# A token's norm factor applied behind PSUM in two feed-forward blocks, with their first tile pairs taken in turn

### Which function is being tuned?

```python
def rmsnorm_2(x, g):
    xf = x.astype(f32)
    y = xf * lax.rsqrt(jnp.mean(xf * xf, axis=-1, keepdims=True) + EPS)
    return (y * g.astype(f32)).astype(x.dtype)

def swiglu_2(x, w_gate, w_up, w_down):
    return (jax.nn.silu(x @ w_gate) * (x @ w_up)) @ w_down

def hybrid_layer(...):
    x = x + 0.5 * swiglu_2(rmsnorm_2(x, norm_ffn1), ffn1_gate, ffn1_up, ffn1_down)
    h = rmsnorm_2(x, norm_mix)
    ...                                  # two attention branches
    x = x + merged @ w_out
    x = x + 0.5 * swiglu_2(rmsnorm_2(x, norm_ffn2), ffn2_gate, ffn2_up, ffn2_down)
```

### Which lines change?

In blocks 6 and 8 (`raw`) the chunks are no longer normed. `u_high` (ScalarE) and `u_low` (VectorE) split `h` times the gain, chunk by chunk as the residual is made. The matmuls of tiles 0 to 3 go pair by pair (tiles 0 and 1 over all chunks, then 2 and 3) and not four together; the matmul that sums the squares follows them, and the eight small matmuls that stood behind it at the two transitions are gone. ScalarE makes the high parts of tiles 4 and 5 ahead of `rstd`. `rstd` goes to SBUF, and VectorE multiplies each gate tile (PSUM to SBUF) and each up tile (PSUM in place) by it; SiLU reads the scaled gate.

```diff
--- before.py
+++ after.py
@@ -79,6 +79,8 @@
         b = {"n": n, "kind": kind, "tok": tok_in, "tok_out": tok_out, "layer": layer, "part": part,
              "t_body": t, "t_out": t + body_tiles[kind], "f": f, "ada": ada.get(n, (0, 0, 0)),
              "np": norms - 2, "up": norms, "rp": sums, "gp": gated, "pc": pieces, "split": tok_out == FULL,
+             "raw": layer is None and kind == "ffn",
+             "vp": sum(len(halves(x["tok"])) for x in out if not x["raw"]), "rn": sum(x["raw"] for x in out),
              "pieces": out_pieces(kind, tok_out)}
         norms += len(halves(tok_in))
         sums += len(halves(tok_out))
@@ -429,6 +431,7 @@
     lat_done = sem("lat_done")
     ln_done, rstd_h_ready, rstd_y_ready = sem("ln_done"), sem("rstd_h_ready"), sem("rstd_y_ready")
     v1_ready, uhi_ready, ulo_ready = sem("v1_ready"), sem("uhi_ready"), sem("ulo_ready")
+    gate_scaled, up_scaled = sem("gate_scaled"), sem("up_scaled")
     silu_ready, g_ready, ghi_ready, gu_ready = sem("silu_ready"), sem("g_ready"), sem("ghi_ready"), sem("gu_ready")
     y_evac, ysq_ready, yacc_ready, yss_ready = sem("y_evac"), sem("ysq_ready"), sem("yacc_ready"), sem("yss_ready")
     sqsum_zero, ymul_ready = sem("sqsum_zero"), sem("ymul_ready")
@@ -472,6 +475,15 @@
     def other(tok):
 
         return slice(0, CTX) if tok == LAT else LAT
+
+    def v_count(b, p, c):
+
+        return 2 * c + p + 1 if b["n"] == 0 else CH * (b["vp"] + p) + c + 1
+
+    def plain_gain(b, c):
+
+        g = COL["norm2"] + b["part"] * CH + c
+        return col[:, g:g + 1]
 
     def shift_of(b, m, c):
         n = MODS * b["layer"] + 3 * b["part"] * CH + c
@@ -720,7 +732,9 @@
 
         def rstd_h(nb, p, tok):
             act.wait_ge(hss_ready, nb["np"] + p + 1)
-            rstd_of(psum[:, RSTD, tok], psum[:, SUMS, tok], 1.0 / D, rstd_h_ready, log=rstd[:, tok])
+            total, kept = psum[:, RSTD, tok], rstd[:, tok]
+            out, log = (kept, total) if nb.get("raw") else (total, kept)
+            rstd_of(out, psum[:, SUMS, tok], 1.0 / D, rstd_h_ready, log=log)
 
         def rstd_y(b, p, tok):
             act.wait_ge(yss_ready, b["gp"] + p + 1)
@@ -728,7 +742,11 @@
 
         def u_high(nb, p, tok, c):
 
-            act.wait_ge(v1_ready, u_count(nb, p, c))
+            if nb["raw"]:
+                act.wait_ge(h_ready, CH * (nb["np"] + p) + c + 1)
+                scalar.activation(u_hi[:, c, tok], h[:, c, tok], ACT.Identity, scale=plain_gain(nb, c)).then_inc(uhi_ready, 1)
+                return
+            act.wait_ge(v1_ready, v_count(nb, p, c))
             if nb["layer"] is None:
                 scalar.activation(u_hi[:, c, tok], v1[:, c % 4, tok], ACT.Copy).then_inc(uhi_ready, 1)
             else:
@@ -781,14 +799,18 @@
                 if b["layer"] is not None:
                     rstd_y(b, p, tok)
                     for c in range(CH):
+                        if nb.get("raw"):
+                            u_high(nb, p, tok, c)
                         square(nb, p, tok, c)
                         if p == 0:
                             at(f"r{c}")
                 if p == 0:
                     at("m")
+                if nb.get("raw"):
+                    heads_to(t0 + 5)
                 rstd_h(nb, p, tok)
                 if nb["n"] < len(BLOCKS):
-                    for c in range(CH):
+                    for c in range(CH if not nb["raw"] else 0):
                         u_high(nb, p, tok, c)
                         if p == 0:
                             at(f"v{c}")
@@ -800,8 +822,12 @@
             for m in range(FCH):
                 gate, up, j = t0 + 2 * m, t0 + 2 * m + 1, m % 2
                 tile_done(gate)
-                act.wait_ge(gu_ready, FCH * f + m + 1)
-                scalar.activation(s_up[:, j, tok], psum[:, pair_bank(m), tok], ACT.Silu).then_inc(silu_ready, 1)
+                if b["raw"]:
+                    act.wait_ge(gate_scaled, FCH * b["rn"] + m + 1)
+                    scalar.activation(s_up[:, j, tok], s_up[:, j, tok], ACT.Silu).then_inc(silu_ready, 1)
+                else:
+                    act.wait_ge(gu_ready, FCH * f + m + 1)
+                    scalar.activation(s_up[:, j, tok], psum[:, pair_bank(m), tok], ACT.Silu).then_inc(silu_ready, 1)
                 refill(gate)
                 tile_done(up)
                 refill(up)
@@ -835,6 +861,8 @@
                         piece_square(b, i)
                     refill(t)
                 if b["layer"] is None:
+                    if nb.get("raw"):
+                        u_high(nb, 0, LAT, j)
                     square(nb, 0, LAT, j)
 
         def mixer(b):
@@ -1017,8 +1045,7 @@
 
         def norm_gain(b, m, c):
             if m is None:
-                g = COL["norm2"] + b["part"] * CH + c
-                return col[:, g:g + 1]
+                return plain_gain(b, c)
             return a_col[:, 3 * m + b["part"], c:c + 1]
 
         def hacc(nb, p, tok, c):
@@ -1044,7 +1071,10 @@
 
             (_, m), = conds({**nb, "tok": tok})
             dve.wait_ge(uhi_ready, u_count(nb, p, c))
-            if nb["layer"] is None:
+            if nb["raw"]:
+                last = vec.scalar_tensor_tensor(out=u_lo[:, c, tok], in0=h[:, c, tok], scalar=plain_gain(nb, c),
+                                                in1=u_hi[:, c, tok].bitcast(F32), op0=ALU.mult, op1=ALU.subtract)
+            elif nb["layer"] is None:
                 last = vec.tensor_tensor(u_lo[:, c, tok], v1[:, c % 4, tok], u_hi[:, c, tok].bitcast(F32), ALU.subtract)
             else:
                 last = vec.scalar_tensor_tensor(out=u_lo[:, c, tok], in0=v1[:, c % 4, tok], scalar=shift_of(nb, m, c),
@@ -1096,10 +1126,16 @@
                         if c >= 2:
                             hacc(nb, p, tok, c - 2)
                         residual_add(b, p, tok, c)
+                        if nb.get("raw") and c:
+                            u_low(nb, p, tok, c - 1)
                         here(f"r{c}")
+                    if nb.get("raw"):
+                        u_low(nb, p, tok, CH - 1)
                     hacc(nb, p, tok, CH - 2)
                 hacc(nb, p, tok, CH - 1)
                 here("m")
+                if nb.get("raw"):
+                    return
                 dve.wait_ge(rstd_h_ready, nb["np"] + p + 1)
                 if nb["n"] == len(BLOCKS):
                     return
@@ -1153,6 +1189,17 @@
                         ada(ada_tile("body", slot), n0 + 2 * m + x, SUMS)
                 if m == 2 * first - 1:
                     ada_finish(n0, n0 + 4 * first)
+                if b["raw"]:
+                    if m == 0:
+                        dve.wait_ge(rstd_h_ready, b["np"] + 1)
+                    dve.wait_ge(tile_used, b["t_body"] + 2 * m + 1)
+                    dve.wait_ge(gu_ready, FCH * f + m - 2 + 1 + PAIR0)
+                    vec.tensor_tensor(s_up[:, j, tok], psum[:, pair_bank(m), tok], rstd[:, tok], ALU.mult)\
+                       .then_inc(gate_scaled, 1)
+                    dve.wait_ge(tile_used, b["t_body"] + 2 * m + 2)
+                    up = psum[:, pair_bank(m) + 1, tok]
+                    vec.tensor_tensor(up, up, rstd[:, tok], ALU.mult).then_inc(up_scaled, 1)
+                    dve.wait_ge(up_scaled, FCH * b["rn"] + m + 1)
                 dve.wait_ge(silu_ready, FCH * f + m + 1)
                 dve.wait_ge(tile_used, b["t_body"] + 2 * m + 2)
                 vec.tensor_tensor(s_up[:, j, tok], s_up[:, j, tok], psum[:, pair_bank(m) + 1, tok], ALU.mult)\
@@ -1174,6 +1221,10 @@
                                              in1=h[:, j, tok], op0=ALU.mult, op1=ALU.add).then_inc(h_ready, 1)
                     if j:
                         hacc(nb, 0, LAT, j - 1)
+                        if nb.get("raw"):
+                            u_low(nb, 0, LAT, j - 1)
+                if nb.get("raw"):
+                    u_low(nb, 0, LAT, CH - 1)
                 return
             vec.memset(sqsum[:, tok], 0.0).then_inc(sqsum_zero, 1)
             dve.wait_ge(sqsum_zero, n + 1)
@@ -1374,9 +1425,9 @@
 
             return BLOCKS[b["n"] + 1]["np"] + p
 
-        def h_sum(nb, p):
-
-            tok = halves(FULL)[p]
+        def h_sum(nb, p, tok=None):
+
+            tok = tok or halves(FULL)[p]
             pe.wait_ge(hacc_ready, (CH - 1) * (nb["np"] + p + 1))
             mm(psum[:, SUMS, tok], ones[:, :], sq_of(CH - 1, tok), start=True, stop=True).then_inc(hss_ready, 1)
 
@@ -1418,6 +1469,14 @@
                 if count:
                     last.then_inc(tile_used, count)
 
+            if before is not None and before["layer"] is None and b["raw"]:
+                for a, e in ((0, 2), (2, 4)):
+                    for k in range(CH):
+                        for t, bank, _ in tiles[a:e]:
+                            last = run(0, t, bank, [k])
+                            if k == CH - 1:
+                                last.then_inc(tile_used, 1)
+                return
```

(8 more changed lines are left out.)

### Where does the old version spend its time?

How to read it: one execution, slowest core, us unless ns; L and a number is a source line. 1 busy time by engine, 2 the same in 40 slices (tenths; PEclk the granted TensorE clock), 3 DMA queues, 4 the chain that set the end, 5 groups by cost and what they waited for, 6 DMA issues and landing times. The chain is left out here.

```text
span 2461.2 us, 35950 instructions
## 1 busy us (share of the span) xinstructions
PE 2343.2 (95%) x14500; PEld 2072.0 (84%) x14500; DVE 1482.9 (60%) x2351; ACT 911.7 (37%) x1461; POOL 1358.7 (55%) x688
## 2 busy tenths in 40 slices
PE   7999998899899999999999998889989999999998
PEld 5887888677688778898788886789989999999998
DVE  8999896666569997969963145563234212564421
ACT  4222224345442222242222234444444444544443
POOL 3565554122235555544554452268868886466986
PEclk9999999999999999999999998999999999999999
DMA  6655452111125554525533322135535564344554
GB/s 272 215 187 184 153 178 75 65 56 61 43 69 219 184 180 161 175 93 195 181 109 92 96 82 69 65 133 181 180 114 204 181 191 146 101 145 148 192 181 135
DMA packets 97364, 350.09 MB, mean 142 GB/s; under 512 B 10928, under 2 KB 10928, under 8 KB 96816
## 3 DMA queue, kind: packets, MB, share of 16 engines
q1 hardware_dynamic: 97200, 347.81, 41.8%
HBM read 346.71 MB, written 1.05 MB: 141 GB/s over the span
## 5 line engine op out<-in xcount | busy, mean ns | idle before, releaser
L656 POOL TENSOR_TENSOR w_lo<-w_raw,w_hi 128x1024 fp32r<-128x1024 f32 (+3 forms) x684 | 1358.5, 2006 | 1085.5 <-ACT w_hi L676 1084.6
L1354 PE MATMUL psum<-u_hi,w_hi 128*128 128x256 f32 (+1 forms) x2912 | 978.3, 336 | 16.6 <-DVE sq L1158 5.1
L1358 PE MATMUL psum<-u_lo,w_hi 128*128 128x256 f32 (+1 forms) x2912 | 951.2, 327 | 3.0 <-DVE u_lo L1050 3.0
L1355 PE MATMUL psum<-u_hi,w_lo 128*128 128x256 f32 (+1 forms) x2912 | 950.0, 326 | 0.0
L676 ACT ACTIVATE w_hi<-w_raw 128x1024 fp32r<-128x1024 f32 (+1 forms) x522 | 533.2, 1032 | 420.1 <-PE psum L1358 347.1
L1354 PEld LDWEIGHTS psum<-u_hi,w_hi 128*128 128x128 f32 x2912 | 558.5, 192 | 97.7 <-DVE sq L1158 24.0
L1358 PEld LDWEIGHTS psum<-u_lo,w_hi 128*128 128x128 f32 x2912 | 557.7, 192 | 51.6 <-DVE u_lo L1050 5.3
L1355 PEld LDWEIGHTS psum<-u_hi,w_lo 128*128 128x128 f32 x2912 | 558.7, 192 | 43.6 <-issue 2.9
L1354 PE MATMUL psum<-gu_hi,w_hi 128*128 128x256 f32 (+1 forms) x1188 | 379.3, 319 | 0.0
L1355 PE MATMUL psum<-gu_hi,w_lo 128*128 128x256 f32 (+1 forms) x1188 | 378.1, 318 | 0.0
L1358 PE MATMUL psum<-gu_lo,w_hi 128*128 128x256 f32 (+1 forms) x1188 | 378.1, 318 | 0.0
(11 more groups left out here) (147 smaller groups left out, 1964.1 us busy)
## 6 DMA issues: line engine op xcount, KB each, us to landing
w_raw<-in_ffn_in SPq DMA_DIRECT2D x264, 512.0 KB, 3.6
w_raw<-in_ffn_out SPq DMA_DIRECT2D x96, 448.0 KB, 3.4
ada_hi<-in_ada_w SPq DMA_DIRECT2D x48, 512.0 KB, 3.6
ada_lo<-in_ada_w SPq DMA_DIRECT2D x48, 512.0 KB, 3.5
w_raw<-in_ffn_out SPq DMA_DIRECT2D x48, 512.0 KB, 3.5
ada_out<-in_ada_w SPq DMA_DIRECT2D x32, 512.0 KB, 4.4
w_raw<-in_b_qkv SPq DMA_DIRECT2D x30, 512.0 KB, 3.5
w_raw<-in_da_in SPq DMA_DIRECT2D x24, 512.0 KB, 3.5
```

The source lines that it names most:

```text
L656: last = pool.tensor_tensor(w_lo[:, slot, w], w_raw[:, slot, w], w_hi[:, slot, w].bitcast(F32), ALU.subtract)
L1354: mm(out, w_hi[:, slot, w], x_hi, start=start and n == 0, stop=False)
L1355: mm(out, w_lo[:, slot, w], x_hi, start=False, stop=False)
L1358: last = mm(out, w_hi[:, slot, w], x_lo, start=False, stop=stop and n == len(ks) - 1)
```

### What were the times without the change?

| what | value |
|---|---|
| time, median of 3 runs | 2464.56 us (2462.93 to 2469.82) |
| profiled execution: time / span | 2463.02 us / 2461.2 us |
| granted TensorE clock, mean | 0.988 |
| busy share of the span | TensorE 95%, VectorE 60%, ScalarE 37%, GpSimd 55% |
| high part of a weight tile (ScalarE, L676) | 522 times, 1032 ns each |
| low part of a weight tile (GpSimd, L656) | 684 operations, 2006 ns each |
| SiLU of a gate tile (L804) / product with the up tile (L1158) | 492 ns / 552 ns each, both widths together |
| block 6: last matmul of block 5 to first matmul on `u_hi` | 1816.4 to 1832.9 us |
| block 8: last matmul of block 7 to first matmul on `u_hi` | 2256.0 to 2260.6 us |
| window 1816.70 to 1828.60 / 1828.60 to 1832.90 / 1832.90 to 1844.40: granted clock | 0.82 / 0.50 / 0.93 |

### What did the forecast say?

TensorE, 95% busy, was taken to bound both feed-forward blocks. Gains of 5.3 us in the first and 2.0 in the second, less half a microsecond, sum to about 7 of 2464.6 us: 2457.5 us, range 2453.5 to 2462.5.

### What happened to the run time?

The kernel needs nearly the same time, 0.46% less.

The time went from 2465.07 us (median of 8 runs) to 2454.68 us (median of 8 runs, 2452.12 to 2458.31): ratio 0.9954, 95% interval 0.9945 to 0.9964, so 8.9 to 13.6 us were saved. The span of the profiled execution went from 2461.2 to 2450.4 us.

What follows compares the result with a forecast made beforehand.

Steps and rivals of the forecast that it cites:

- what bounds the second block: Start of block 8: TensorE gains 4.6 us, gives back 2.5 us waiting for tile 6's high part on ScalarE; gain 2.0 us.
- the term of the first block: Start of block 6: factor at 1838.6 us, tile 6 at 1846 instead of 1851.3; gain 5.3 us.
- half a microsecond: Deduction from block 6's gain, in case the clock is low during the sparse first pair of tiles.
- pair 0 ends near 1831: Block 6: tiles 0 and 1 finish near 1831 us, after the last residual add moves to about 1829.
- pair 1 near 1837: Block 6: tiles 2 and 3 finish near 1837 us, so the factor comes at 1838.6.
- The way to slower: Every pair: two added VectorE multiplications, behind casts stretched from 0.3 to 2 us, delay SiLUs; about 2473 us, slower 0.07.

### Why the forecast of 2457.5 us was right in direction and 3 us short

**The main cause.** The change lets the first matmuls of the two feed-forward blocks begin before the norm factor is known. Ahead of the first block (block 6), the first matmul on the split chunks came 13.06 us after the first residual product before, and comes 1.77 us after it now, 11.3 us earlier; the way from it to the seventh tile (tile 6) got 2.8 us longer; 8.48 us remain. In the second block (block 8) that first matmul started 4.93 us after the start of the last matmul of the attention block, and starts 0.12 us after it now, 4.8 us earlier; the way to tile 6 got 2.5 us longer, and 2.31 us remain. With the change in the first block alone tile 6 came 23.09 us after the first residual product, as with the whole change (31.57 before); with it in the second alone it came 20.37 us after the attention block's last residual add, again as with the whole change (22.68 before). Measured as a whole: 0.9954, interval 0.9945 to 0.9964.

**Right: what bounds the second block.** The forecast said that TensorE gains 4.6 us at the start and gives back 2.5 us as a wait at tile 6, because ScalarE makes that tile's high part behind the factor, the SiLU table load and two SiLUs: gain 2.0 us. The wait was 2.71 us and the gain 2.31, and from the factor's end to the high part it took 3.8 us as forecast. The reason holds too: with the high part moved ahead of the second SiLU the wait was 0.57 us. That move is worth little by itself, since 1.1 us of waiting came back two tiles later and each block ended only 0.8 us earlier.

**Wrong: the term of the first block, 5.3 us, of which half a microsecond was then taken off; measured 8.48.** The failed step is the one that lets the first two tiles run over all chunks, "pair 0 ends near 1831", and then the next two, "pair 1 near 1837". It took the order in pairs for this block too, and the diff's condition (`before["layer"] is None`) keeps it to the second block. Here four tiles run together: 12 matmuls per chunk at 0.12 us are 1.44 us, and a chunk's low part comes every 1.39 us (VectorE: product, sum of squares, add, low part). So TensorE is fed without a gap from the second chunk on, and the first phase ends 4.9 us after the start of the last residual add: the statistic comes 14.04 us after the first product, where the forecast has about 17.1. With pairs in turn in this block as well the statistic came at 17.06 us and tile 6 at 26.12, a gain of 5.45 us: the forecast had timed that program. The half microsecond taken off for a low clock in the sparse first pair was wrong as well: with pairs in turn here the granted clock was 1.00 from 1822.5 to 1849.0 us. It was the kernel before that lost by the clock. There TensorE idled for 7.96 us ahead of the statistic, and its granted clock was at the 1.2 GHz level from before the statistic to 1834.4 us; in the change it is 1.00. The statistic and the clock in the kernel before, then the clock in the changed kernel (the third number from the end):

```profile
1828.64 1.22 PE L1381 MATMUL psum<-sq,ones 128*128 128x256 f32 x2 [7.96 <-DVE sq L1034]
```

```profile
1824.10:1834.40 10.30, 5.76 (x25) 5.58 (x26) 7.76 (x23) 4.52 (x12) 0.00 (x0) 0.51 0.00 0
```

```profile
1822.00:1832.00 10.00, 10.00 (x85) 10.00 (x84) 6.98 (x20) 6.17 (x13) 2.78 (x5) 1.00 0.02 4
```

The Trainium skill, "TensorE: Matmul & The Clock Gate", Part 1: The HAM clock gate, says that the clock follows how busy TensorE has lately been; the two rows agree, with TensorE busy 5.76 of 10.30 us at a clock of 0.51 and 10.00 of 10.00 us at 1.00. What the half clock cost before can be estimated from the kernel before alone: from the statistic's matmul to tile 6 the same code took 22.80 us in the first block and 20.80 in the second, at full clock. By this estimate about 2.0 of the 8.48 us are the clock, and 6.5 the early start itself. No run shows the split directly: in the kernel before with 24 more small matmuls ahead of this block the clock fell all the same, and tile 6 came after 31.81 us.

**Wrong by omission: block 7, the attention between the two.** It took 1.98 us longer (231.53 to 233.51 from the last add of block 6 to its own). In all five kernels with the change in the first block, one execution each, it took 232.7 to 233.5 us, in the three without it 231.4 to 231.5. The splits that the change adds beside its last residual adds are not the cause: with the change in the first block alone, where they are absent, it took 233.15 us, and with the change in the second alone, where they are present, 231.36. The granted clock (the third number from the end) is low at other places, in the changed kernel at these:

```profile
2015.30:2040.00 24.70, 23.64 (x182) 23.42 (x183) 7.12 (x19) 12.06 (x23) 13.34 (x15) 0.93 0.48 171
2160.00:2170.00 10.00, 8.67 (x50) 8.70 (x51) 5.12 (x7) 5.64 (x9) 6.70 (x3) 0.66 0.15 39
2212.00:2232.00 20.00, 17.66 (x147) 17.46 (x146) 9.96 (x13) 10.45 (x15) 15.34 (x8) 1.00 0.54 165
```

The kernel before has 1.00 where the first two lie (the second at 2170 to 2180 us), and is low at the third:

```profile
2024.00:2048.00 24.00, 21.66 (x175) 20.98 (x175) 7.70 (x20) 11.69 (x22) 13.95 (x18) 1.00 0.47 173
2220.00:2240.00 20.00, 17.66 (x135) 17.46 (x135) 9.42 (x12) 8.68 (x11) 14.07 (x7) 0.91 0.50 159
```

Over the stretch from 140 to 150 us behind block 6's last add the granted clock was 0.80 to 0.85 in all five kernels with the change in the first block and 1.00 in the three without it. That the low stretches fall elsewhere is shown; that they make the whole 1.98 us, and why they move, was not isolated.

**The sum, and some luck.** 8.48 and 2.31 less 1.98 make 8.8 us by the traces; the medians give 10.4, with an interval from 8.9. The rest, 1.6 us, is not assigned: the same code ahead of the change reached the first residual product at 1817.8 to 1824.2 us in eight profiles. With the change in the first block alone the kernel took 5.2 us less than before, with it in the second alone 2.0 us less, so these times make only 7.2. That the forecast came as near as 2.8 us is in part luck: it priced the first block 3.7 us too low and left out the 2.0 us that block 7 gave back.

**The way to slower did not come.** It feared that the two added multiplications per pair, queued behind stretched casts, would delay every pair; its time of about 2473 us was given without a sum. Rows of VectorE in the fourth and fifth pair of the changed kernel, beside GpSimd's low parts (from 1838.24 to 1857.80 without a pause):

```profile
1846.90 0.43 DVE L1201 TENSOR_TENSOR psum<-psum,rstd 128x256 f32<-128x256 f32 x1 [2.46 <-PE psum L1409]
1847.37 0.42 DVE L1205 TENSOR_TENSOR sq<-sq,psum 128x256 f32<-128x256 f32 x1
1847.83 0.39 DVE L1208 CAST gu_hi<-sq 128x256 fp32r<-128x256 f32 x1
1848.25 2.51 DVE L1210 TENSOR_TENSOR gu_lo<-sq,gu_hi 128x256 fp32r<-128x256 f32 x1
...
1853.59 1.95 DVE L1208 CAST gu_hi<-sq 128x256 fp32r<-128x256 f32 x1
1855.57 2.51 DVE L1210 TENSOR_TENSOR gu_lo<-sq,gu_hi 128x256 fp32r<-128x256 f32 x1
```

The multiplications, with one operand in PSUM, keep their 0.42 us; the subtraction of two SBUF operands stretches to 2.51. The Trainium skill, "SBUF — State Buffer", Who interferes with whom, has this as a rule: with two SBUF inputs a VectorE instruction contends with GpSimd's reads, with one SBUF input (outside the modes in which VectorE uses both of its ports) it does not. The trace agrees, with 0.43 against 2.51 us. The cast from SBUF to SBUF is stretched too, as feared: 0.39 us in the fourth pair, 1.95 in the fifth. VectorE's five operations take 4.2 us in the fourth pair, 5.7 in the fifth and 6.4 in the ninth, against 5.76 us of TensorE's matmuls per pair (48 at 0.12 us); but behind the ninth the tenth took only 2.0, and the delays did not add up. After the first chunk TensorE waited in block 6 only once, at tile 6, for 2.71 us.

**Missed as a worth: the order in pairs in the second block.** The forecast used it without a price. With four tiles together there, in one execution, TensorE waited 2.50 us for the fourth tile's low part, then ran at a granted clock of 0.60 for 4.3 us, and tile 6 came 24.81 us after the last add: 4.44 us later than with pairs, and 2.1 us later than before the whole change. By that trace the pairs are what makes the second block gain at all; in the first, where the low parts are ready and the chunks are slow, the same order costs 3.0 us.

### What carries over to other kernels?

A factor that runs along the free axis of a matmul's output can be applied behind it, and the work on its statistic then leaves the path; read from the trace which next resource the early start meets first, chunks, prepared weights or the engine that prepares the next ones, since about half of what the second block gained at its start went to the last of these (2.5 of 4.8 us). Choose how many tiles share a chunk by comparing the matmul time per chunk with the pace of the chunks (1.44 against 1.39 us in the first block here) and by when the weights are ready, and do it for each place by itself. Before timing an order, follow the condition that switches it on for each of its callers.

### What did the runs show that was not expected?

Filling an idle TensorE with small matmuls did not hold its clock: in the kernel before with 24 more of them it was busy 7.13 us of 7.30, then idle for 2.4 us, and the granted clock was at half (1.2 GHz) for the next 6 us all the same. The length of a pause does not tell it alone: in the changed kernel the granted clock stayed at 1.00 behind the wait of 2.71 us at tile 6, and with four tiles together in the second block it was 0.60 behind a wait of 2.50 us. And with the gain at one place the low stretches of the clock lay elsewhere in the attention block that follows, which took 1.2 to 2.0 us longer than before in all five kernels that had the change in the first block.
